# The samples' state update four steps ahead, the last state staged elsewhere, decays in halves, and probability copies on ScalarE

## What was changed

- The first sample's update runs in steps 10 to 12 in place of 15 and 16; samples 1 to 7 begin at steps 14, 17, ... 32 in place of 17, 20, ... 35.
- The prompt's last state is copied from PSUM to `LAST_STATE`, the first 2048 words of `G`, and stored in four parts. Before its copy ScalarE waits until `newconvT`, which lay there, is stored; before step 16's gate is written to `G`, it waits for the four stores.
- ScalarE decays the first 8 pieces of a sample's state one step ahead of the other 8.
- ScalarE copies the turned probabilities from PSUM at the head of steps 16 to 23, in place of VectorE.
- The GpSimd queue issues its transfers in a new order: the doubling of the keys comes behind the store of the first sample's state, and two of the four parts of the last state behind the load of the third sample's state.

```diff
--- before.py
+++ after.py
@@ -250,6 +250,7 @@
         SBC = at("X", 4096, 5120, 8)
         HS = [at("X", 2048 * i, 2048 * (i + 1)).rearrange("p (j n) -> p j n", n=STATE) for i in range(2)]
         T2 = at("S", 0, 2048)
+        LAST_STATE = at("G", 0, 2048)
         BB = [at("S", 2048, 3072), at("X", 4096, 5120)]
         AC_ROWS = at("S", 704, 704 + SEQ, SSM_HEADS)
         AB = [at("X", 1024 * i, 1024 * (i + 1)).rearrange("p (q t) -> p q t", t=SEQ) for i in range(4)]
@@ -440,6 +441,8 @@
 
             o = buffer_of[half] + 512 * (2 * part + t)
             return w_low[:, o:o + 512]
+
+        SAMPLE_STEPS = [10] + [14 + 3 * b_ for b_ in range(BATCH_S - 1)]
 
         def sample_rows(k, n=1):
 
@@ -1447,7 +1450,7 @@
                            ).then_inc(sem("s_v_out"), 16)
             pool.dma_start(outs["s_swa_v"][1:P, :], ins["swa_v"][1:P, :]).then_inc(sem("s_v_out"), 16)
             pool.wait_ge(sem("new_conv"), 1)
-            pool.dma_start(outs["newconvT"], NEWC).then_inc(sem("small_out"), 16)
+            pool.dma_start(outs["newconvT"], NEWC).then_inc(sem("new_conv_out"), 16)
 
             def load_state(b):
                 if b >= 2:
@@ -1483,17 +1486,13 @@
             load_state(1)
             pool.wait_ge(sem("bc_rows_out"), 16)
             load_bc(1)
-            pool.wait_ge(sem("qk_ready"), 10)
-            for hh in range(2):
-                own = KD.rearrange("p (j hh) t -> p hh j t", hh=2)[:, hh]
-                for rows in (slice(0, 64), slice(64, P)):
-                    pool.dma_start(own[rows], KR[64 * hh:64 * (hh + 1)]).then_inc(sem("keys_doubled"), 16)
-            pool.wait_ge(sem("keys_doubled"), 64)
-            pool.dma_start(outs["p_swa_kT"], KD[0:64, :, P:SEQ]).then_inc(sem("small_out"), 16)
-            for g in range(4):
+            wait_filled(pool, ("y", 7))
+            load_bc(0)
+
+            def store_last_state(g):
                 wait_drained(pool, ("state", g))
-            load_bc(0)
-            pool.dma_start(outs["p_ssm"], at("S", 0, 2048)).then_inc(sem("p_ssm_out"), 16)
+                pool.dma_start(outs["p_ssm"][:, 512 * g:512 * (g + 1)], LAST_STATE[:, 512 * g:512 * (g + 1)]
+                               ).then_inc(sem("p_ssm_out"), 16)
 
             def store_state(b):
                 pool.wait_ge(sem("state_new"), b + 1)
@@ -1503,17 +1502,31 @@
 
             for b in range(BATCH_S):
                 store_state(b)
+                if b == 0:
+                    store_last_state(0)
+                    pool.wait_ge(sem("qk_ready"), 10)
+                    for hh in range(2):
+                        own = KD.rearrange("p (j hh) t -> p hh j t", hh=2)[:, hh]
+                        for rows in (slice(0, 64), slice(64, P)):
+                            pool.dma_start(own[rows], KR[64 * hh:64 * (hh + 1)]).then_inc(sem("keys_doubled"), 16)
+                    store_last_state(1)
                 if b + 2 < BATCH_S:
                     pool.wait_ge(sem("sample_y"), b + 1)
                     load_bc(b + 2)
                     load_state(b + 2)
-                if b == 2:
+                if b == 0:
+                    store_last_state(2)
+                    store_last_state(3)
+                if b == 1:
+                    pool.wait_ge(sem("keys_doubled"), 64)
+                    pool.dma_start(outs["p_swa_kT"], KD[0:64, :, P:SEQ]).then_inc(sem("small_out"), 16)
+                if b == 4:
                     for part in range(2):
                         pool.wait_ge(sem("new_key"), part + 1)
                         pool.dma_start(outs["s_swa_kT"][part], RING[part][0:64, :]).then_inc(sem(f"s_k_out{part}"), 16)
             pool.wait_ge(sem("samples_done"), 1)
             pool.dma_start(WR, ins["w_router"].rearrange("(k p) n -> p k n", p=P)).then_inc(sem("router_in"), 16)
-            for name, n in (("p_mem_out", 32), ("p_v_out", 16), ("small_out", 32), ("p_ssm_out", 16),
+            for name, n in (("p_mem_out", 32), ("p_v_out", 16), ("small_out", 16), ("new_conv_out", 16), ("p_ssm_out", 64),
                             ("s_ssm_out0", 64), ("s_ssm_out1", 64), ("s_k_out0", 16), ("s_k_out1", 16), ("s_v_out", 32)):
                 pool.wait_ge(sem(name), n)
 
@@ -1657,7 +1670,15 @@
                 act.wait_ge(sem("segments"), u + 1)
                 a.activation(D[:, 0:2, :], D[:, 0:2, :], ACT.Exp).then_inc(sem("decay_exp"), 1)
 
+            def swa_turned(u):
+                if u >= 2:
+                    wait_filled(act, ("o", u - 2))
+                for back in range(u % 2 + 1):
+                    evac(("pt", u, back), PTS[u % 2][:, 512 * back:512 * (back + 1)], 512)
+
             for i in range(42):
+                if 16 <= i < 24:
+                    swa_turned(i - 16)
                 if 17 <= i < 25:
                     u = i - 17
                     g, blk = u // 2, u % 2
@@ -1685,6 +1706,8 @@
                                  accum_out=at("ST", st + 2, st + 3))
                     a.activation(p[:, MEM:2 * MEM], b[:, MEM:2 * MEM], ACT.Exp, bias=at("ST", st + 1, st + 2),
                                  scale=MEM_D ** -0.5, accum_out=at("ST", st + 3, st + 4)).then_inc(sem("exps"), 1)
+                if i == 16:
+                    act.wait_ge(sem("p_ssm_out"), 64)
                 if i < 40:
                     evac(("zg", i), Z[:, i, :] if i < 16 else G[:, i - 16, :], T)
                 if i == 4:
@@ -1705,8 +1728,9 @@
                 if 10 <= i < 14:
                     if i == 10:
                         wait_filled(act, ("y", 7))
+                        act.wait_ge(sem("new_conv_out"), 16)
                     g = i - 10
-                    evac(("state", g), at("S", 512 * g, 512 * (g + 1)), 512)
+                    evac(("state", g), LAST_STATE[:, 512 * g:512 * (g + 1)], 512)
                 if i in (12, 13):
                     for h in (2 * i - 24, 2 * i - 23):
                         if h == 0:
@@ -1714,13 +1738,14 @@
                         else:
                             act.wait_ge(sem("mq_scaled"), h + 1)
                         rstd(("ss_mq", h), RS, MEM_D, T)
-                if 14 <= i < 38 and (i - 14) % 3 == 0:
-                    b_ = (i - 14) // 3
-                    act.wait_ge(sem(f"state_in{b_ % 2}"), 16 * (b_ // 2 + 1))
-                    for j in range(XS_T):
-                        h = HS[b_ % 2][:, j, :]
-                        last = a.activation(h, h, ACT.Copy, scale=EX[:, 1, j, b_:b_ + 1])
-                    last.then_inc(sem("state_decayed"), 1)
+                for b_, first in enumerate(SAMPLE_STEPS):
+                    if first - 1 <= i <= first:
+                        half = i - first + 1
+                        act.wait_ge(sem(f"state_in{b_ % 2}"), 16 * (b_ // 2 + 1))
+                        for j in range(8 * half, 8 * (half + 1)):
+                            h = HS[b_ % 2][:, j, :]
+                            last = a.activation(h, h, ACT.Copy, scale=EX[:, 1, j, b_:b_ + 1])
+                        last.then_inc(sem("state_decayed"), 1)
                 if i == 28:
                     wait_drained(act, ("zg", 15))
                     a.activation(at("Z"), at("Z"), ACT.Silu).then_inc(sem("z_active"), 1)
@@ -2142,13 +2167,6 @@
                 p = SMS[u % 2].rearrange("p (k w) -> p k w", w=256)[:, :, 0:width]
                 done(dve, v.tensor_tensor(p, p, over(total, width), ALU.mult), "probs")
 
-            def swa_turned(u):
-                if u >= 2:
-                    wait_filled(dve, ("o", u - 2))
-                for back in range(u % 2 + 1):
-                    b = wait_filled(dve, ("pt", u, back))
-                    drains(v.tensor_copy(PTS[u % 2][:, 512 * back:512 * (back + 1)], b[:, :]), ("pt", u, back))
-
             def mem_max(h):
                 b = wait_filled(dve, ("ms", h))
                 st = 20 + 6 * (h % 2)
@@ -2175,14 +2193,14 @@
                 H = HS[b_ % 2]
                 if piece == 0:
                     if b_ == 0:
-                        dve.wait_ge(sem("p_ssm_out"), 16)
+                        wait_filled(dve, ("y", 7))
                     dve.wait_ge(sem(f"bb_in{b_ % 2}"), 16 * (b_ // 2 + 1))
                     t2 = T2.rearrange("p (g j n) -> p g j n", g=4, n=STATE)
                     bcast = BB[b_ % 2][:, 0:512].rearrange("p (g n) -> p g n", g=4).unsqueeze(2).to_broadcast([P, 4, 4, STATE])
                     xdt = XS[:, :, b_].rearrange("p (g j) -> p g j", g=4).unsqueeze(3).to_broadcast([P, 4, 4, STATE])
                     link(v.tensor_tensor(t2, bcast, xdt, ALU.mult))
                 elif piece == 1:
-                    dve.wait_ge(sem("state_decayed"), b_ + 1)
+                    dve.wait_ge(sem("state_decayed"), 2 * b_ + 2)
                     h2 = H.rearrange("p j n -> p (j n)")
                     done(dve, v.tensor_tensor(h2, h2, T2, ALU.add), "state_new")
                 else:
@@ -2234,8 +2252,6 @@
                     if i == 13:
```

(9 more changed lines are left out.)

## The program it belongs to

```python
def step(h, inp):                                  # ssd: a sample's state
    s, d = inp
    return h * d[..., None, None] + s, h           # decayed state plus B x dt
y_off = jnp.einsum('bctgn,bcgrpn->bctgrp', cc, h_prev) * jnp.exp(acum)[..., None]

def window_attend(q, k, v, qpos, kpos, sink):      # prompt: 4 key heads x 2 blocks
    s = jnp.einsum('...qkgd,...skd->...kgqs', q, k).astype(jnp.float32) * (ATT_HEAD_DIM ** -0.5)
    ...
    p = jnp.exp(s - m)
    p = p / (jnp.sum(p, axis=-1, keepdims=True) + jnp.exp(snk - m))
    return jnp.einsum('...kgqs,...skd->...qkgd', p.astype(v.dtype), v)
```

## Where the time went without the edit

| | |
|---|---|
| time, median of 3 runs | 811.11 us (805.33 to 814.43) |
| the profiled execution's own time | 808.74 us, span 806.9 us |
| TensorE busy | 749.7 us (93%) |
| VectorE busy | 510.7 us (63%) |
| ScalarE busy | 322.2 us (40%) |
| chain that ended last | TensorE 60%, DMA 16%, VectorE 13%, SP queue 5%, ScalarE 4% |
| HBM traffic | 232 MB, 288 GB/s over the span |

### One profiled run, no edit

How to read it: one execution, slowest core, us unless ns; L and a number is a source line. 1 busy time by engine, 2 the same in 40 slices (tenths; PEclk the granted TensorE clock), 3 DMA queues, 4 the chain that set the end, 5 groups by cost and what they waited for, 6 DMA issues and landing times.

```text
span 806.9 us, 14232 instructions
## 1 busy us (share of the span) xinstructions
PE 749.7 (93%) x5888; PEld 603.1 (75%) x5888; DVE 510.7 (63%) x894; ACT 322.2 (40%) x653; POOL 28.6 (4%) x54
## 2 busy tenths in 40 slices
PE   5999999999999998999998999999999999976975
PEld 4899999999777885668865999998956554433432
DVE  5863889984788549998868799667552333312322
ACT  5354446544566343654765656344322011000000
POOL 0000000000100100001000000000000000000000
PEclk9999999999999999999999999999979999989998
DMA  9445555665536558888899596946879999999994
GB/s 370 171 164 210 174 192 186 216 227 179 209 107 218 191 186 304 338 310 318 322 374 392 205 358 235 361 162 238 352 299 410 420 420 421 421 420 421 421 421 185
DMA packets 33845, 232.58 MB, mean 288 GB/s; under 512 B 3920, under 2 KB 4200, under 8 KB 7136
## 3 DMA queue, kind: packets, MB, share of 16 engines
q1 hardware_dynamic: 27936, 199.56, 64.0%
q0 software_dynamic: 5840, 32.05, 10.8%
HBM read 216.72 MB, written 15.37 MB: 288 GB/s over the span
## 4 chain that ended last, share of the span: by engine, by line
PE 60%; DMA 16%; DVE 13%; SPq 5%; ACT 4%; issue 2%; POOL 0%; DVEq 0%; ACTq 0%; POOLq 0%
PE bank L563 16%; PE bank L551 12%; PE bank L960 8%; DMA M<-in_w_exp_gate 7%; SPq L1406 5%; PE bank L1135 4%; DMA M<-in_w_exp_down 3%; DVE at_r L235 3%; PE bank L620 3%; DMA M<-in_mem_v 2%; PE bank L1181 2%; DMA out_p_ssm<-M 1%; PE bank L1113 1%; ACT M L1722 1%; DVE M L2334 1%
## 5 line engine op out<-in xcount | busy, mean ns | idle before, releaser
L235 DVE TENSOR_TENSOR at_r<-W,at_r 128x1024 fp32r<-128x1024 f32 x100 | 121.1, 1221 | 65.2 <-ACT at_r L1551 42.2
L551 PE MATMUL bank<-HN,W 128*128 128x264 f32 x640 | 150.6, 389 | 0.0
L563 PE MATMUL bank<-at_r,at_r 128*128 128x264 f32 (+1 forms) x1152 | 141.1, 284 | 0.9 <-ACT M L1527 0.9
L563 PEld LDWEIGHTS bank<-at_r,at_r 128*128 128x128 f32 x1152 | 139.9, 188 | 1.3 <-DVE at_r L235 1.2
L551 PEld LDWEIGHTS bank<-HN,W 128*128 128x128 f32 x640 | 119.9, 190 | 24.1 <-issue 3.8
L960 PE MATMUL bank<-at_r,at_r 128*128 128x264 f32 x960 | 119.9, 285 | 1.9 <-DVE M L2357 1.1
L960 PEld LDWEIGHTS bank<-at_r,at_r 128*128 128x128 f32 x960 | 117.8, 188 | 2.8 <-issue 1.3
L1527 ACT ACTIVATE M<-bank 128x264 f32<-128x264 f32 (+4 forms) x110 | 43.7, 407 | 146.3 <-PE bank L551 70.4
L1135 PE MATMUL bank<-M,W 128*32 128x256 f32 x1024 | 65.8, 412 | 19.0 <-DMA M<-in_w_exp_up 15.2
L1551 ACT ACTIVATE at_r<-W 128x1024 fp32r<-128x1024 f32 x60 | 62.5, 1053 | 16.4 <-PE bank L563 12.4
L1135 PEld LDWEIGHTS bank<-M,W 128*32 128x32 f32 x1024 | 33.5, 118 | 46.6 <-DMA M<-in_w_exp_up 16.3
(11 more groups left out here) (367 smaller groups left out, 935.6 us busy)
## 6 DMA issues: line engine op xcount, KB each, us to landing
W<-in_w_in SPq DMA_DIRECT2D x42, 1024.0 KB, 5.1
M<-in_w_exp_gate SPq DMA_DIRECT2D x32, 1024.0 KB, 24.4
M<-in_w_exp_up SPq DMA_DIRECT2D x32, 1024.0 KB, 24.8
M<-in_w_exp_down SPq DMA_DIRECT2D x32, 1024.0 KB, 25.5
W<-in_w_mem_kv SPq DMA_DIRECT2D x8, 1024.0 KB, 7.1
M<-in_mem_kT SPq DMA_DIRECT2D x8, 1024.0 KB, 6.5
M<-in_state_ssm POOLq DMA_DIRECT2D x8, 1024.0 KB, 7.7
out_s_ssm<-M POOLq DMA_DIRECT2D x8, 1024.0 KB, 7.0
```

The costliest lines, as they stand in the source:

```text
L235: return eng.tensor_tensor(low, x, high.bitcast(F32), ALU.subtract)
L551: mm = pe.matmul(bank[:, 0:n], w[:, k, P * c:P * (c + 1)], x[:, k, 0:n], start=(k == 0), stop=(k == KT - 1))
L563: mm = pe.matmul(bank[:, 0:n], w[:, k, :], x_[:, k, 0:n], start=(k + i == 0), stop=(k == KT - 1 and i == 2))
```

## On the chip

The edit cost 1.1% of the run time.

The changed kernel takes 818.55 us in the median (815.82 to 825.01) against 810.94 us before: a ratio of 1.0106, 95% interval 1.0062 to 1.015 (this ratio and those below are the ones on record, not the quotients of the two medians, from which they differ by up to 0.2%). It is slower by 1%, and above the range of 796 to 812 us. The profiled execution took 816.31 us, its span is 814.4 us.

The account below looks back on a forecast made before the run. VectorE was taken to pace steps 16 to 21, TensorE after the change. About 4.5 us there plus 2 to 3 us at the value loads: 811 less 7 is about 804 us, between 796 and 812.

Parts of the forecast that it names:

- the strongest way to a slower kernel: Keys' doubling and ScalarE's step 16 wait each hold TensorE one slow load: 17.7 us lost, about 822 us; slower chance 0.11.
- The gain in steps 16 to 24: Steps 16 to 21: VectorE, pacing the stage, loses some 9 us; TensorE's idle time limits the gain to about 4.5 us.
- The main reason given for that gain: Steps 16 to 21: twelve copies of turned probabilities, about 7.7 us, leave VectorE for ScalarE, where they take 7.2 us.
- the wait for the store of the last state: Before the change VectorE waits 1.33 us for this store; with the first sample at steps 10 to 12 it no longer does.
- The 2 to 3 us at the samples' values: At the samples' last two value loads (8.87 and 10.42 us), state transfers leave the stretch, gaining 2 to 3 us.
- That time won or lost in these steps lasts to the end: All work behind the stage, expert loads too, starts when it is over, so the gain of 7 us should last.

## Afterwards

### Why the prediction was wrong

**The main cause.** The change was forecast to gain 7 us and lost 7.6 (818.55 against 810.94 us). The loss is one wait of TensorE: 13.1 us at step 28 for a weight chunk of 1 MB. The reordered GpSimd program issues the store of the samples' new window keys at 378.80 us, 15 us later than before. SP may not refill the buffer that holds these keys until the store has landed, so it stood at that wait for 36.4 us (18.7 before), and the chunk came behind the refill in SP's program. SP issued the values and the chunk 15.5 us later (389.14 against 373.67 us) and TensorE was 2.5 us ahead (step 27 at 384.59 against 387.12 us): 18 us later for TensorE, of which 13.1 became a wait, so the chunk had had some 5 us to spare. (It landed 12.0 us after its issue, at 385.7 us, in the kernel before, and TensorE came to it at 390.69; in the changed kernel it took 12.2 us.) With the store issued one sample earlier in the changed kernel, the wait was gone and the time was 807.24 us (812.13 us for the kernel before, measured beside it). With the store issued one sample later in the kernel before, and nothing else changed, TensorE waited 13.6 us for the same chunk and the time was 828.58 us (against the same 812.13). With the chunk issued ahead of the refill and the store left late, the changed kernel took 807.85 us (against 811.25). The Trainium skill ("DMA: Bandwidth & Descriptors", section "Two DMAs through the same engine are not ordered") says that the issuing engine has to wait on the first transfer's semaphore before it issues one that depends on it. The page speaks of a transfer that reads what an earlier one wrote; here the refill overwrites what the store still reads, and the kernel orders the two by such a wait, for which SP stood 36.4 us.

**The step that failed: "the strongest way to a slower kernel".** The prediction searched the new GpSimd order for waits that could reach TensorE, and priced the doubling of the keys and the four stores of the last state, at one slow load each. Neither held TensorE: between 285 and 460 us of the changed kernel TensorE waits a microsecond or more only for the chunk (13.1 us), for VectorE's maxima (2.0) and for a load of values (1.1). The third move in the same order, the store of the new keys from behind sample 2 to behind sample 4, was shown in the diff and not priced. Its reader was not in the diff: the wait stands in SP's program, two loads ahead of a weight chunk. The sum was built from engines and the samples' transfers and took for granted that weights arrive.

**The wait cost more than its 13.1 us.** From step 27 to step 28 the changed kernel needs 21.17 us (384.59 to 405.76 us) where the kernel before needs 5.73: 15.4 us more. Behind the wait the next 12 matmuls take 1.12 and 3.58 us, where in the kernel before the same groups take 0.60 and 1.89:

```profile
401.43 1.12 PE L786 MATMUL bank<-M 128*128 128x128 f32 x4 [13.12 <-DMA W<-in_w_in]
402.34 3.58 PE L795 MATMUL bank<-M 128*128 128x256 f32 x8
...
390.69 0.60 PE L783 MATMUL bank<-M 128*128 128x128 f32 x4
391.12 1.89 PE L792 MATMUL bank<-M 128*128 128x256 f32 x8
```

The granted clock is 0.50 from 400 to 404 us, the lower of TensorE's two clocks, 1.2 GHz. That is 2.2 us more.

**The gain in steps 16 to 24: right in kind and near in size, but paid for ahead of it.** The prediction gave 4.5 us, TensorE's idle time in two stretches of these steps. From step 16 to step 24 the changed kernel needs 56.61 us against 62.11, a gain of 5.50. But steps 13 to 16 take 22.95 us against 20.05, a loss of 2.90. The last piece of the first sample, two operations of 2.29 us, now stands on VectorE between the scalings of the memory queries, the attention scores' first maxima come later, and TensorE waits 1.97 us for them (0.69 before); the projection's 16 matmuls after that take 5.37 us for 3.83, with a granted clock of 0.50 from 301 to 303 us:

```profile
299.00 1.26 PE L743 MATMUL bank<-M 64*128 64x128 f32 x16 [1.97 <-DVE M L2151]
300.19 5.37 PE L554 MATMUL bank<-HN,W 128*128 128x264 f32 x16
...
297.67 1.16 PE L740 MATMUL bank<-M 64*128 64x128 f32 x16 [0.69 <-DVE M L2126]
298.76 3.83 PE L551 MATMUL bank<-HN,W 128*128 128x264 f32 x16
```

Together the stage gains 2.6 us, not 4.5.

**The main reason given for that gain was wrong.** The prediction took VectorE's twelve copies, 7.7 us, as most of what held the stage, and the wait for the store of the last state, 1.33 us, as the rest. With the store of the new keys put back and the copies back on VectorE, the time was 807.37 us against 807.24 with the copies on ScalarE. In the stage they cost 0.9 us (steps 13 to 24 take 80.48 against 79.55 us), and that is gone again by step 37, in the waits for the samples' values. The gain came with the rest of the change, so that the size came out near is partly luck. The trace of the kernel before points to two causes, argued and not run apart. TensorE's waits of 1.48 and 1.24 us (at 312.51 and 321.22 us) end behind VectorE's update of the first sample, which had waited for the store of the last state; its wait of 1.34 us (at 330.96 us) ends with a ScalarE evacuation that stood behind 16 decays of 4.77 us in one piece. With the copies back, VectorE was as busy as before (19.16 and 19.24 us of the two stretches of 20) while TensorE idled 0.78 us in them instead of 4.47, so its busy share did not tell what TensorE waited for.

**The 2 to 3 us at the samples' values were not there.** The prediction counted them at the end of the stage, where TensorE waits for the last loads of the samples' memory values: it held that these were slow because the states' transfers shared the DMA engines with them, and that those transfers would leave. With the store put back, the state update is three steps ahead and the DMA share of 425 to 445 us is 0.83 instead of 0.94, and still the last load takes 11.03 us in the chain (10.42 before) and TensorE waits 2.6 us for values (2.4 before). Steps 24 to 37 take 75.14 us against 75.07. One state's transfer had not left: the last sample's store, issued at 427.33 us, took 12.4 us to land, over most of that load. So the 2 to 3 us were not there, but whether the states' transfers bind these loads was not tested.

**That time won or lost in these steps lasts to the end** holds in the main: the kernel before with the late store loses 15.9 us between steps 27 and 28 and 16.5 us in the end (828.58 against 812.13 us). The change's 12.9 us at step 28 (405.76 against 392.85 us) are 11.4 at step 37 and 7.5 in the span. Some 2 us of that are the kernel before's own: in its profile 595 to 600 us was granted a clock of 0.50, in the changed one the like stretch, 605 to 610 us, has 1.00, and over it the difference falls from 11.4 to 9.0 us. The remainder was not traced to a cause.

### What to carry to other kernels

When a transfer is moved within a queue, look up who waits for its semaphore, in every program and not only in the diff, and what stands behind that wait on the waiter's queue: a queue that issues in program order turns a late store into a late load of something unrelated. Price it by the slack that the waited-for thing had before (here some 5 us, against a delay of 18). And take busy work off an engine only where the trace shows the slow engine waiting for that very work: 7.7 us of copies on an engine that was 92 to 94% busy were worth 0.9 us in the stage and nothing that shows in the time.

### What the runs showed of the hardware that was not expected

A wait of TensorE need not be long for its clock to fall, and a longer one need not make it fall. In the changed kernel the granted clock was 0.50 (1.2 GHz) from 301 to 303 us, a microsecond or two behind a wait of only 1.97 us, and 16 matmuls that take 3.83 us in the steps after it took 5.37; in the three other runs with the earlier state update the same matmuls took 4.81 to 5.51 us behind the same wait. But with the store put back TensorE waited 2.61 us near 440 us, and the granted clock stayed at 1.00 before and after it; the kernel before waited 1.48 and 1.64 us (at 312.51 and 442.42 us) at 1.00. So the length of a single wait does not tell what it costs. After the 13.1 us wait the matmuls took about twice their time (3.58 us for 1.89) at a granted clock of 0.50.

Transfers issued close together take longer to land. The chunk that stood behind the store landed 12.2 us after its issue, where the median chunk of its kind lands in 5.0 us; two ring loads, three chunks and a state's store were issued between 387.56 and 390.84 us, and the DMA share of 385 to 405 us is 0.92. The late store was not needed for it: in the kernel before, the same chunk, issued at 373.67 us within 2.1 us of two ring loads and a state's store, took 12.0 us, and the chunk issued at 390.9 us, with only a state's load still on its way, took 5.3.
